# Attention items cut as pairs of query blocks, eight a unit, with the weighted sums moved directly behind the scores

**Profiler page.** How to read it: one execution, slowest core, us unless ns; L and a number is a source line. 1 busy time by engine, 2 the same in 40 slices (tenths; PEclk the granted TensorE clock), 3 DMA queues, 4 the chain that set the end, 5 groups by cost and what they waited for, 6 DMA issues and landing times.

```text
span 1392.5 us, 26410 instructions; the slowest of 8 cores (1385.0 to 1392.5 us)
## 1 busy us (share of the span) xinstructions
PE 1318.5 (95%) x9152; PEld 722.0 (52%) x9152; DVE 685.4 (49%) x972; ACT 559.6 (40%) x1087; POOL 406.5 (29%) x491
## 2 busy tenths in 40 slices
PE   3879999999899899989899999999999999999997
PEld 2445556666666666757444444544444444444443
DVE  4769983365566566467744444952222333111223
ACT  4635433376577577576721221731111332111111
POOL 3729994164155136042000000721100111000000
PEclk9989999999999999999999999999999999999999
DMA  9575542323224204174561112618844113444011
GB/s 243 181 188 158 135 136 55 79 67 81 47 52 121 51 23 113 40 129 108 150 136 21 26 16 68 205 32 152 154 76 86 48 46 72 77 77 78 16 61 61
DMA packets 59936, 127.52 MB, mean 92 GB/s; under 512 B 7184, under 2 KB 33824, under 8 KB 59680
## 3 DMA queue, kind: packets, MB, share of 16 engines
q0 software_dynamic: 24416, 56.14, 23.6%
q1 hardware_dynamic: 34096, 64.98, 14.1%
q10 hardware_dynamic: 1296, 4.72, 1.2%
HBM read 155.06 MB, written 22.63 MB: 128 GB/s over the span
## 4 chain that ended last, share of the span: by engine, by line
PE 82%; issue 4%; DVE 3%; ACT 3%; POOL 3%; DMA 3%; SPq 1%; DVEq 0%; ACTq 0%; POOLq 0%
PE ps L343 63%; PE ps L1756 8%; PE ps L1444 4%; PE ps L1146 2%; PE ps L1118 2%; DMA xin<-x_own 2%; POOL usum L505 1%; ACT lnd L1264 1%; DMA u<-u_d 1%; PE ps L1745 1%; DVE xsp L762 1%; SPq L442 1%; PE ps L1640 1%; DVE tmp L1336 1%; POOL stat L481 1%
## 5 line engine op out<-in xcount | busy, mean ns | idle before, releaser
L343 PE MATMUL ps<-h2T,wf 128*128 128x512 bf16 x1408 | 304.2, 379 | 0.0
L343 PEld LDWEIGHTS ps<-h2T,wf 128*128 128x128 bf16 x1408 | 137.8, 98 | 166.1
L343 PE MATMUL ps<-hT_own,wq 128*128 128x512 bf16 x768 | 184.9, 389 | 4.1 <-ACT qT L1206 3.3
L1806 DVE TENSOR_TENSOR aT<-sgf,ps 128x512 bf16<-128x512 f32 x88 | 60.5, 688 | 237.1 <-PE ps L343 237.1
L1773 ACT ACTIVATE sgf<-ps 128x512 f32<-128x512 f32 x88 | 52.7, 599 | 244.9 <-PE ps L343 244.9
L1756 PE MATMUL ps<-wf,aT 128*128 128x512 bf16 x660 | 144.1, 379 | 0.0
L1336 DVE SCALAR_TENSOR_TENSOR tmp<-ps,bias 128x256 f32<-128x256 f32 (+3 forms) x296 | 128.1, 496 | 6.8 <-PE ps L1118 5.1
L343 PE MATMUL ps<-hT_own,wglu 128*128 128x512 bf16 (+1 forms) x640 | 120.1, 342 | 6.9 <-DVE uT L782 4.4
L1226 ACT ACTIVATE P<-tmp 128x256 bf16<-128x256 f32 (+2 forms) x256 | 106.5, 466 | 43.8 <-DVE tmp L1336 43.6
L343 PEld LDWEIGHTS ps<-hT_own,wq 128*128 128x128 bf16 x768 | 71.7, 99 | 87.3 <-issue 17.6
L343 PE MATMUL ps<-hT_own,hT_halo 128*128 128x512 bf16 x512 | 116.4, 379 | 0.0
(11 more groups left out here) (150 smaller groups left out, 1823.5 us busy)
## 6 DMA issues: line engine op xcount, KB each, us to landing
wf<-w_f POOLq DMA_DIRECT2D x55, 512.0 KB, 6.5
wq<-w_qkv POOLq DMA_DIRECT2D x12, 768.0 KB, 8.4
xin<-x_own SPq DMA_DIRECT2D x16, 512.0 KB, 10.8
x<-x_own SPq DMA_DIRECT2D x16, 512.0 KB, 17.4
y<-x SPq DMA_DIRECT2D x15, 512.0 KB, 2.6
bias<-bias SPq DMA_DIRECT2D x12, 512.0 KB, 6.5
xin<-x_halo ACTq DMA_DIRECT2D x9, 512.0 KB, 5.7
u_d<-uT SPq DMA_DIRECT2D x8, 520.0 KB, 4.7
```

Source lines behind the costliest of these rows:

```text
L343: ins = e.matmul(out, l, r, start=(start and i == 0), stop=(stop and i == len(pairs) - 1))
L1806: e.tensor_tensor(out=self.aT[:, j, qq * 512:(qq + 1) * 512], in0=self.sgf[n % 2][:, :], in1=self.bank[self.p6_pair(n) + 1][:, :], op=ALU. ...
```

**Old kernel.**

- median of 3 runs (lowest to highest): 1397.27 us (1393.06 to 1397.61)
- time of the profiled execution: 1394.07 us
- its span, slowest core (all cores): 1392.5 us (1385.0 to 1392.5)
- TensorE (PE) busy: 1318.5 us, 95%
- VectorE (DVE) busy: 685.4 us, 49%
- ScalarE (ACT) busy: 559.6 us, 40%
- GpSimd (POOL) busy: 406.5 us, 29%
- chain that ended last: PE 82%, issue 4%, DVE 3%, ACT 3%, POOL 3%, DMA 3%

**Computes.**

```python
# one residual block: x + norm(mix(attention, convolution)), then x + norm(SwiGLU)
h = rms_norm(x, g_pre_mix); z = h @ w_in                    # q, k, v, glu_in, z_ga, z_gc
# dilated attention, 3 groups of 8 heads of 64: dilation 1, 4, 16; blocks of 128 queries,
# each query sees itself and the 128 steps before it in its residue class
s = einsum('brnqhd,brnkhd->brnhqk', qb, kb) * Dh ** -0.5 + bias
s = where(valid[:, None], s, NEG_INF); lse = logsumexp(s); p = exp(s - lse)
o = einsum('brnhqk,brnkhd->brnqhd', p, vb)
alpha = softmax(stack(lses)); y_attn = einsum(alpha, stack(outs)) @ w_attn_out
u = glu(glu_in + b_glu); u = depthwise_conv(u, 31 taps) + b_dw
y_conv = silu(layer_norm(u)) @ w_conv_out + b_conv_out
x = x + rms_norm((sigmoid(z_ga) * y_attn + sigmoid(z_gc) * y_conv) @ w_mix_out)
gate, up = split(rms_norm(x) @ w_ffn_in); x = x + rms_norm((silu(gate) * up) @ w_ffn_out)
```

**Patch.** An item becomes two query blocks with all the keys that they see: eight items in each unit, 96 in all, 48 groups. In units with more than one block a class, an item has three key blocks (128, 256 and 128 queries); in dilation 16 it has two classes of two key blocks. The two heads' score matmuls alternate. `stt` and exp take both heads at once, [128, 1024]. The weighted sums of the group before stand directly behind the scores, ahead of all the projection steps. On VectorE `stt` stands first, then the norm products, then the additions to `acc`, then the projections' evacuations. The first group of a new pair of heads is copied to `acc` one group later than others. On ScalarE all reciprocals stand at a group's end. The steps of the convolution's layer norm lie on single items of groups 3 to 42.

```diff
 def unit_items(u):
-    hp, g, s, dl, M, nb, KW = unit(u)
-    return [(c, [j for j in (j0, j0 + 1) if j <= nb]) for c in range(dl) for j0 in range(0, nb + 1, 2)]
+    nb = unit(u)[5]
+    return [divmod(2 * i, nb) for i in range(8)]
+def item_parts(u, idx):
+    hp, g, s, dl, M, nb, KW = unit(u)
+    c, b = unit_items(u)[idx]
+    if nb > 1:
+        return [(c, b, b, 0, 128), (c, b + 1, b, 128, 256), (c, b + 2, b + 1, 384, 128)]
+    return [(c + i, j, 0, 256 * i + 128 * j, 128) for i in range(2) for j in range(2)]
...
-NTMP, NP = 4, 8          # [128, 512] each
+NTMP, NP = 2, 4          # [128, 1024] and [128, 2, 512]
...
-        G_ = GROUP_OF[CLOSED_AT[(3 * hp_ + 2, k_ // 2 * 2 + 1)]] + 2
+        G_ = GROUP_OF[ITEM0[3 * hp_ + 2] + k_ // 2 * 2 + 1] + 2
...
-        avail = [GROUPS[G][0] for G in range(5, 67) if G not in NORM_AT and G + 1 not in NORM_AT]
+        avail = [gi for G in range(3, 43) if G not in NORM_AT for gi in GROUPS[G]]
...
     def p2_scores(self, e, u, idx):
-        for h in range(2):
-            bank = self.bank[2 + gi % 2 * 2 + h]
-            if gi >= 2:
-                e.wait_ge(*tk.at("stt", gi - 2, h))
...
-            for jj, j in enumerate(jl):
-                ins = e.matmul(bank[:, lo:hi], ...)
-            ins.then_inc(*tk.inc("sc", gi, h))
+        if gi >= 2:
+            e.wait_ge(*tk.at("stt", gi - 2))
...
+        for c, j, b, col, n in item_parts(u, idx):
+            for h in range(2):
+                ins = e.matmul(self.bank[2 + gi % 2 * 2 + h][:, col:col + n], ...)
+        ins.then_inc(*tk.inc("sc", gi))
...
     def p2_pv(self, e, gi):
+        e.wait_ge(*tk.at("exp", gi))
+        if gi >= 2:
+            e.wait_ge(*tk.at("acc", gi - 2))
+        parts = sorted(item_parts(u, idx), key=lambda part: -part[4])
+        for h in range(2):
+            for i, (c, j, b, col, n) in enumerate(parts):
+                at = h * 256 + (col // 256 * 128 if n == 128 else 0)
+                ins = e.matmul(self.bank[6 + gi % 2][:, at:at + n], ...)
+        ins.then_inc(*tk.inc("pv", gi))
...
     def p2_tensor(self, e):
-            for u, k in work[:-1]:
+            for gi in before:
+                self.p2_pv(e, gi)
+            for u, k in work:
                 self.p2_proj(e, u, k)
-            for gi in before[:-1]:
-                self.p2_pv(e, gi)
-            for u, k in work[-1:]:
-                self.p2_proj(e, u, k)
-            for gi in before[-1:]:
-                self.p2_pv(e, gi)
...
     def p2_vector(self, e):
+        def opens_pair(G):
+            u, idx = ITEMS[GROUPS[G][0]]
+            return u > 0 and u % 3 == 0 and idx == 0
         for G in range(NG):
-            for hp, k in NORM_AT.get(G - 1, ()):
-                if k < 6:
-                    self.norm_product(e, hp, k)
             for gi in GROUPS[G]:
                 stt(gi)
-            for u, k in work[:-1]:
-                self.p2_evac_vector(e, u, k)
+            for hp, k in NORM_AT.get(G - 1, ()):
+                self.norm_product(e, hp, k)
+            if G > 1 and opens_pair(G - 2):
+                for gi in GROUPS[G - 2]:
+                    evac_pv(gi)
...
-            for hp, k in NORM_AT.get(G, ()):
-                if k >= 6:
-                    self.norm_product(e, hp, k)
-            for gi in before[:-1]:
-                evac_pv(gi)
-            for u, k in work[-1:]:
-                self.p2_evac_vector(e, u, k)
-            for gi in before[-1:]:
-                evac_pv(gi)
+            if G > 0 and not opens_pair(G - 1):
+                for gi in GROUPS[G - 1]:
+                    evac_pv(gi)
+            for u, k in work:
+                self.p2_evac_vector(e, u, k)
```

More of the change, by code:

```diff
@@ L128, in unit_items @@
 def unit_items(u):
+    nb = unit(u)[5]
+    return [divmod(2 * i, nb) for i in range(8)]
+def item_parts(u, idx):
     hp, g, s, dl, M, nb, KW = unit(u)
-    return [(c, [j for j in (j0, j0 + 1) if j <= nb]) for c in range(dl) for j0 in range(0, nb + 1, 2)]
-def item_cols(u, j, jj):
-    nb = unit(u)[5]
-    return jj * 256 + (128 if j == 0 else 0), jj * 256 + (128 if j == nb else 256)
+    c, b = unit_items(u)[idx]
+    if nb > 1:
+        return [(c, b, b, 0, 128), (c, b + 1, b, 128, 256), (c, b + 2, b + 1, 384, 128)]
+    return [(c + i, j, 0, 256 * i + 128 * j, 128) for i in range(2) for j in range(2)]
 def proj_steps(u):
@@ L176 @@
 NG = len(GROUPS)
-NTMP, NP = 4, 8
+NTMP, NP = 2, 4
 ITEMS = [(u, idx) for u in range(NU) for idx in range(NITEM[u])]
-def pv_roles(u, it):
-    hp, g, s, dl, M, nb, KW = unit(u)
-    c, jl = it
-    out = []
-    for jj, j in enumerate(jl):
[L187 to L206, removed]
 def fills(G):
@@ L861, in p2_tiles @@
         self.qT, self.kT, self.V = [[x, y] for x, y in zip(slot0, slot1)]
-        self.tmp = [A.alloc("tmp%d" % i, [128, 512], F32) for i in range(3)]
-        self.P = [A.alloc("P%d" % i, [128, 512], BF16) for i in range(6)]
+        self.tmp = [A.alloc("tmp%d" % i, [128, 1024], F32) for i in range(NTMP)]
+        self.P = [A.alloc("P%d" % i, [128, 2, 512], BF16) for i in range(2)]
         self.o_p4b = self.o_p4 + 32 * 1024
@@ L875, in p2_tiles @@
         self.lt2 = [over(nc, "lt2_0", [128, 512], F32, o_oT + 9216), A.alloc("lt2_1", [128, 512], F32)]
-        self.P += [A.alloc("P%d" % i, [128, 512], BF16) for i in range(6, NP)]
-        self.tmp += [A.alloc("tmp%d" % i, [128, 512], F32) for i in range(3, NTMP)]
+        self.P += [A.alloc("P%d" % i, [128, 2, 512], BF16) for i in range(2, NP)]
         self.sT = over(nc, "sT", [128, KC, T], BF16, self.o_wq + 2048)
@@ L981, in p2_sync @@
             if 2 <= u + 1 < NU:
-                e.wait_ge(*tk.at("stt", ITEM0[u] - 1, 1))
+                e.wait_ge(*tk.at("stt", ITEM0[u] - 1))
                 e.dma_start(out=self.bias[(u + 1) % 2][:, :, :].rearrange("p a b -> p (a b)"),
@@ L1008, in p2_sync @@
                     if k == 1:
-                        e.wait_ge(*tk.at("sc", ITEM0[NU - 1] - 1, 1))
+                        e.wait_ge(*tk.at("sc", ITEM0[NU - 1] - 1))
                     if k == 2:
@@ L1100, in p2_scores @@
         hp, g, s, dl, M, nb, KW = unit(u)
-        c, jl = unit_items(u)[idx]
         gi = ITEM0[u] + idx
@@ L1107, in p2_scores @@
             e.wait_ge(*tk.at(*evac_key(n - 3)))
-        for h in range(2):
-            bank = self.bank[2 + gi % 2 * 2 + h]
-            if gi >= 2:
-                e.wait_ge(*tk.at("stt", gi - 2, h))
[L1112 to L1120, removed]
-            ins.then_inc(*tk.inc("sc", gi, h))
+        if gi >= 2:
+            e.wait_ge(*tk.at("stt", gi - 2))
+        else:
+            e.wait_ge(*tk.at("u", KC - 1, -1))
+            e.wait_ge(*tk.at("cv", KC - 1, 3))
+        for c, j, b, col, n in item_parts(u, idx):
+            for h in range(2):
+                hs = slice(64 * h, 64 * h + 64)
+                ins = e.matmul(self.bank[2 + gi % 2 * 2 + h][:, col:col + n],
+                               self.kT[s][hs, c * KW + j * 128:c * KW + (j + 1) * 128],
+                               self.qT[s][hs, c * M + b * 128:c * M + b * 128 + n], start=True, stop=True)
+        ins.then_inc(*tk.inc("sc", gi))
     def p2_pv(self, e, gi):
@@ L1135, in p2_pv @@
             e.wait_ge(*tk.at(*evac_key(n - 3)))
[L1136 to L1155, removed]
-    def p2_wait_pv(self, e, gi):
[L1159 to L1165, removed]
+        e.wait_ge(*tk.at("exp", gi))
[5 more added lines that the diff above has]
+                at = h * 256 + (col // 256 * 128 if n == 128 else 0)
+                ins = e.matmul(self.bank[6 + gi % 2][:, at:at + n],
+                               self.V[s][:, c * (nb + 1) + j, h:h + 2, :].rearrange("p e d -> p (e d)"),
+                               self.P[gi % NP][:, h, col:col + n], start=(h == 0 and i == 0),
+                               stop=(h == 1 and i == len(parts) - 1))
+        ins.then_inc(*tk.inc("pv", gi))
+    def p2_wait_pv(self, e, gi):
+        e.wait_ge(*self.tk.at("pv", gi))
     def p2_tensor(self, e):
@@ L1173, in p2_tensor @@
             before = GROUPS[G - 1] if G > 0 else []
-            for u, k in work[:-1]:
+            for gi in before:
+                self.p2_pv(e, gi)
+            for u, k in work:
                 self.p2_proj(e, u, k)
-            for gi in before[:-1]:
-                self.p2_pv(e, gi)
-            for u, k in work[-1:]:
-                self.p2_proj(e, u, k)
-            for gi in before[-1:]:
-                self.p2_pv(e, gi)
         e.wait_ge(*tk.at("wgt", 1))
         for h in range(2):
-            e.wait_ge(*tk.at("stt", NALL - 1, h))
+            e.wait_ge(*tk.at("stt", NALL - 1))
             self.gate_product(e, NPRE, h).then_inc(*tk.inc(("ga", "gc")[h], NPRE))
@@ L1196, in wait_raw @@
             e.wait_ge(*self.tk.at("lo", 31))
-            e.wait_ge(*self.tk.at("stt", ITEM0[NU - 1] - 1, 1))
+            e.wait_ge(*self.tk.at("stt", ITEM0[NU - 1] - 1))
     def p2_evac_scalar(self, e, u, k):
@@ L1211, in p2_exp @@
```

(112 more changed lines are left out.)

**Estimate beforehand.** The prediction took TensorE to bound the attention stage. About 14 us gained from score overlap and fewer switches, against 9 us lost at changes of head pair, gave near 6 us faster: 1391 us, range 1379 to 1402 us.

**Effect.** Slower: a run takes 1.3% more time than it did.

| | before | changed |
|---|---|---|
| median (lowest to highest) | 1395.18 us (1393.06 to 1397.61) | 1413.62 us (1410.87 to 1415.47) |
| ratio, 95% interval | 1 | 1.0131 [1.0116, 1.0146] |
| attention stage on core 3, first score matmul to first matmul of the convolution's output | 259.6 to 684.5: 424.9 us | 256.9 to 701.8: 444.9 us |
| waits of TensorE in it | 17.7 us | 41.2 us |
| the rest of it | 407.2 us | 403.7 us |

A forecast was written before the change was run, and what follows sets the result against it.

The forecast's parts named there:

- TensorE bounds the stage, and fewer and wider instructions elsewhere pay little by themselves: Attention stage: TensorE busy 49.66 of 50 us between pair changes; 52 fewer items and fewer VectorE and ScalarE instructions pay little.
- Alternating the heads makes their overlap nearly complete, 6 us gained: Score matmuls: alternating heads takes the 98,304 columns from about 28 us to some 21 to 23 us.
- Fewer switches between kinds of matmul gain 6 to 10 us: TensorE's sequence: some 130 fewer switches of kind, at 0.05 to 0.1 us each, gain another 6 to 10 us.
- A change of head pair costs about 8 us instead of 5.2, 9 us in all: Three head-pair changes: TensorE waits some 5 us, plus 2 to 3 us in the two groups before; 9 us lost.
- VectorE's longer queue may stall ordinary groups too: Ordinary groups: no further overlap, and VectorE's queue ahead of projection evacuations stalls TensorE; about 1403 us; no separate chance given.

**Why the prediction was wrong.**

The prediction was 1391 us (1379 to 1402), faster; measured were 1413.6 us, 1.3% slower. The main cause of the loss is the place of one kind of instruction in VectorE's queue: the evacuation of a group's first projection step (the copy that empties its PSUM bank) stands behind the bias additions, the norm products and the additions to `acc`, and TensorE, which has only two projection banks, stops at the third step. With that evacuation alone moved ahead, the changed kernel took 1395.0 us, a ratio to the kernel before of 0.998 instead of 1.013.

The account on core 3, attention stage only, in us:

| | before | changed | with the evacuation ahead |
|---|---|---|---|
| length of the stage | 424.9 | 444.9 | 422.2 |
| TensorE's waits at the three changes of head pair | 15.5 | 25.4 | 16.4 |
| TensorE's waits elsewhere | 2.2 | 15.8 | 9.5 |
| the rest: work, at whatever clock | 407.2 | 403.7 | 396.3 |
| lost in it to the lower clock (estimate: half of TensorE's work in stretches granted 0.50) | 7.4 | 14.8 | 7.8 |
| work at full clock (estimate: the difference) | 399.8 | 388.9 | 388.5 |

Step by step:

- *TensorE bounds the stage, and fewer and wider instructions elsewhere pay little by themselves.* Right. VectorE and ScalarE lost 420 instructions between them, and the kernel became slower.
- *Alternating the heads makes their overlap nearly complete, 6 us gained.* Wrong in its mechanism. These batches of score matmuls, of the kernel before, show it (1024 columns in the first, 2048 in the second):

```profile
390.23 0.40 PE L1118 MATMUL ps<-qT,kT 64*128 64x128 bf16 x8
390.56 0.40 PE L1146 MATMUL ps<-P,V 128*128 128x128 bf16 x4
...
451.95 0.61 PE L1118 MATMUL ps<-qT,kT 64*128 64x256 bf16 x8
452.50 7.08 PE L343 MATMUL ps<-hT_halo,wq 128*128 128x512 bf16 x32
```

They hand over after 0.33 and 0.55 us. The further 1024 columns cost 0.22 us, 4.7 columns a ns, which is twice the 2.4 of a projection step (4096 in 1.73 us); what brings a whole batch down to 3.7 is about 0.11 us that it pays once, by estimate from these two. So there was no overlap left to gain, and the order adds none: the changed kernel hands 2048 columns over after 0.55 us, and after 0.56 us with the heads not alternated, with the same time (ratio 1.0136 against 1.0131). All score matmuls of the stage, from start to start and with the loss to the lower clock taken off, take 34.4 us before, 26.4 us changed and 27.2 us with the heads not alternated. So the scores did get 8 us shorter, but by 48 batches instead of 76 and by short stalls inside old batches that are gone; alternation gives at most 0.8 us of it. That the term's size was near was luck. The Trainium skill, TensorEngine Tiling (Array Packing), section Overview, gives up to 2x for a dimension of 64 or less; the trace agrees with 4.7 against 2.4 columns a ns once the 0.11 us of a batch are paid.
- *Fewer switches between kinds of matmul gain 6 to 10 us.* Together with the term above 12 to 16 us less work were forecast; measured are 10.9 us (399.8 to 388.9). The forecast counted some 130 switches fewer, but TensorE has 367 batches of one kind in the stage before and 144 after, 223 fewer, so a switch is worth at most about 0.05 us. With the new items and the old orders the same account gives 392.7 us: about 7 us come with the items and about 4 us with the orders, where the weighted sums no longer split the projections.
- *A change of head pair costs about 8 us instead of 5.2, 9 us in all.* Right for the waits: 8.2, 8.1 and 9.0 us against 5.1, 4.7 and 5.7, in all 9.9 more. The wait for the deferred copy is 5.2 us three times.
- *VectorE's longer queue may stall ordinary groups too.* This was named as the way to the other side, at 1403 us, and left out of the sum. This is the step that failed: it should have been a term. The waits away from the changes of pair rose by 13.6 us, and moving the one evacuation ahead took 6.3 us of them away, besides 9.0 us at the changes of pair. Durations known before the change would have shown it. TensorE needs the first step's bank again about 1.5 us (scores and sums) plus two projection steps after the start of a group; VectorE needs 2.4 us for two bias additions, 1.3 to 2.2 us for two additions to `acc` and 0.7 us for the evacuation. That comes too late wherever VectorE has the first step and the second step is short, as at 428.43 us, where it takes 0.45 us.
- *Missing altogether: the clock.* After a wait of 2.6 us the granted clock was 0.72, then 0.57 for another 2.4 us, so that TensorE ran for part of it at the lower of its two levels (1.2 and 2.4 GHz); behind a 5.2 us wait it was 0.54 over 4.2 us. In the stage TensorE did 14.8 us of its work at the lower level before, 29.6 us in the changed kernel and 15.6 us with the evacuation ahead, so by the estimate in the table the change lost 7.4 us more to the clock. The Trainium skill, TensorE: Matmul & The Clock Gate, section What's actually happening, says that a gate sets the clock by how busy the engine has been recently; the trace agrees in that every stretch at the lower level in this stage of the changed kernel begins in or behind a wait. Not every wait is followed by one: another of 2.57 us was followed by 7.25 us at 1.00, and of four waits of 1.9 us for `kT` two were followed by 0.76 over 7.0 us and two by 1.00 over 7.6 us. No run shows what tells them apart.

With measured sizes the account is 10.9 us less work, 7.4 us more lost to the clock, 9.9 us more waiting at the changes of pair and 13.6 us more elsewhere, 20.0 us more in all. These are parts of one measured length, so that they add up proves nothing; they give the sizes. The forecast's terms were 14 less and 9 more, and nothing for the last two. On the average of the eight cores the picture is the same: the stage takes 424.3, 444.8 and 422.3 us, with 18.3, 42.4 and 25.9 us of waiting.

That the position decides is shown by single moves. With the first evacuation moved ahead only away from the norm products the kernel took 1405.1 us; only beside them, 1399.9 us; the two parts add up to the full effect within their intervals. The two halves of the change, tried apart, are both slow: new items with the old queue orders took 1412.4 us, since there norm products and wide bias additions stand ahead of the first `qT` evacuation (waits up to 4.8 us), and old items with the new order took 1459.0 us, with 27.7 us of waits for additions to `acc` and 30.0 us for exps.

With the evacuation ahead the kernel is still only 0.2% faster than the one before: 11.3 us less work on core 3 are nearly used up by 8.2 us more waiting and 0.4 us more of low clock. Left open: what the 0.11 us of a score batch consist of, and whether the deferred copy with its three waits of 5.2 us could be avoided; no run removed it from the changed kernel without changing the order of the rest.

**What to carry to other kernels.**

When groups are made longer and an in-order engine gets its work in a new order, write down for each shared bank the time at which TensorE needs it back and what stands ahead of its evacuation in that queue; do it for ordinary groups too, not only for the rare ones that look dangerous. Put evacuations that TensorE needs within the group ahead of those that it needs only in the next. Count waits of TensorE for more than their length, since work behind them may run at the lower clock: here 15.3 us of waiting less gave 22.7 us on core 3, and 16.5 us gave 22.5 us on the average of the eight cores. Before forecasting a better overlap, take the rate from two batches of different length, and not from one.

**What was not expected of the hardware.**

- Score matmuls of two heads, each of contraction 64, run at twice the column rate of a projection step whether two or three of one head follow each other or the heads alternate (0.56 and 0.55 us for 2048 columns); a batch pays about 0.11 us once, by estimate from 0.33 us for 1024 columns and 0.55 us for 2048.
- A wait of 2.6 us could be followed by a lower clock: eight 512-column matmuls took 2.48 instead of 1.73 us, and 16 score matmuls 0.97 us (377.50 to 378.47) instead of 0.55. Behind another wait of the same length the clock stayed at 1.00.
